# Two activation halves in one product for the units ahead of the state-space convolution, and zero-padded stick-breaking keys

**Profile.** The page is one execution under the profiler, slowest core; times in us unless marked ns, Lnnn a source line. Parts: engine busy times, 40 slices in busy tenths (PEclk is TensorE's granted clock), DMA queues, the critical chain, the costliest instruction groups (busy, mean ns, idle before and its releaser), DMA issues. The chain is left out here.

```text
span 1266.2 us, 18491 instructions
## 1 busy us (share of the span) xinstructions
PE 1246.8 (98%) x7610; PEld 1108.8 (88%) x7610; DVE 927.3 (73%) x1279; ACT 682.6 (54%) x870; POOL 76.4 (6%) x93
## 2 busy tenths in 40 slices
PE   9999999999999999999999999999999999999997
PEld 8878999989988888889998888888888988988886
DVE  6565857775456666666997998788878868788877
ACT  6545353443553444455776656466665574566652
POOL 2000000101000000000002331100000000000000
PEclk9999999999999999999999999999999999999999
DMA  9664645655534556646656654655554744555560
GB/s 293 213 179 133 185 149 173 221 188 199 184 100 166 182 187 197 196 141 201 186 178 205 205 192 150 201 198 195 177 193 137 230 133 133 200 191 182 193 199 34
DMA packets 162404, 227.98 MB, mean 180 GB/s; under 512 B 7661, under 2 KB 123633, under 8 KB 162192
## 3 DMA queue, kind: packets, MB, share of 16 engines
q1 hardware_dynamic: 159200, 216.68, 53.1%
q0 software_dynamic: 2816, 9.52, 2.4%
q10 hardware_dynamic: 304, 0.59, 0.1%
HBM read 225.68 MB, written 1.10 MB: 179 GB/s over the span
## 5 line engine op out<-in xcount | busy, mean ns | idle before, releaser
L1281 DVE TENSOR_TENSOR wlo<-raw,whi 128x2048 fp32r<-128x2048 f32 (+2 forms) x186 | 417.2, 2255 | 116.5 <-ACT whi L817 114.8
L817 ACT ACTIVATE whi<-raw 128x2048 fp32r<-128x2048 f32 (+3 forms) x185 | 346.0, 1883 | 18.6 <-DMA raw<-in_w_xkv 6.5
L2091 PE MATMUL psum<-h_both,whi 128*128 128x512 f32 x714 | 254.7, 396 | 0.0
L2090 PE MATMUL psum<-h_both,wlo 128*128 128x256 f32 x714 | 199.4, 279 | 0.3 <-DVE h_both L1326 0.3
L2059 PE MATMUL psum<-h_both,whi 128*128 128x256 f32 x688 | 195.9, 285 | 0.0
L2061 PE MATMUL psum<-h_both,wlo 128*128 128x256 f32 x688 | 194.6, 283 | 0.0
L2060 PE MATMUL psum<-h_both,whi 128*128 128x256 f32 x688 | 194.6, 283 | 0.0
L2059 PE MATMUL psum<-whi,r_hi 128*128 128x512 f32 x446 | 176.6, 396 | 1.0 <-DVE arena L1630 0.7
L2061 PE MATMUL psum<-whi,r_lo 128*128 128x512 f32 x446 | 173.9, 390 | 0.0
L2060 PE MATMUL psum<-wlo,r_hi 128*128 128x512 f32 x446 | 173.7, 390 | 0.0
L2091 PEld LDWEIGHTS psum<-h_both,whi 128*128 128x128 f32 x714 | 134.0, 188 | 27.5
(11 more groups left out here) (345 smaller groups left out, 1865.8 us busy)
## 6 DMA issues: line engine op xcount, KB each, us to landing
raw<-in_ffn_up SPq DMA_DIRECT2D x44, 1024.0 KB, 5.1
raw<-in_w_in SPq DMA_DIRECT2D x31, 1024.0 KB, 5.9
raw<-in_ssd_in_proj SPq DMA_DIRECT2D x22, 1024.0 KB, 5.4
raw<-in_ffn_down SPq DMA_DIRECT2D x22, 1024.0 KB, 4.9
raw<-in_w_up SPq DMA_DIRECT2D x16, 1024.0 KB, 5.5
raw<-in_w_down SPq DMA_DIRECT2D x16, 1024.0 KB, 5.0
raw<-in_w_xkv SPq DMA_DIRECT2D x8, 1024.0 KB, 5.4
raw<-in_ssd_out_proj SPq DMA_DIRECT2D x8, 1024.0 KB, 5.1
```

The costliest lines, as they stand in the source:

```text
L817: A(whi[u % SLOTS][:, 0:kt * n], raw[u % SLOTS][:, 0:kt * n], ACT.Copy).then_inc(hi_split, 1)
L1281: V.tensor_tensor(wlo[s][:, 0:kt * n], raw[s][:, 0:kt * n], whi[s][:, 0:kt * n].bitcast(F32), ALU.subtract).then_inc(lo_split, 1)
L2090: M(b[:, 0:T], w_lo_k, h_hi[:, k, :], start=False, stop=False)
L2091: return M(b[:, :], w_hi_k, h_both[:, :, k, :], start=False, stop=k == kt - 1)
```

**Starting point.**

- median of three runs: 1267.89 us (1267.83 to 1268.09)
- the profiled execution's own time: 1267.97 us
- its span: 1266.2 us
- granted TensorE clock: 0.998 of full speed
- TensorE busy: 1246.8 us, 98%
- VectorE busy: 927.3 us, 73%
- ScalarE busy: 682.6 us, 54%
- 595 to 677 us: TensorE, VectorE, ScalarE busy: 81.77, 71.65, 57.32 us of 82.00
- 48 products of 256 columns (starts 599.57 to 605.33 us): 5.76 us
- six pairs of 512 and 256 columns elsewhere in the kernel (434.93 to 437.05 us): 2.12 us

**Computes.**

```python
def stick_breaking_attention(q, k, v):        # 8 heads of 64, blocks of 128 tokens
    z = jnp.einsum('bhtd,bhsd->bhts', qb, kb).astype(jnp.float32) * scale
    ...

def ssd_mixer(x, in_proj, conv_w, conv_b, ...):
    zxbcdt = x @ in_proj                      # 256 x 1024 times 1024 x 6176
    z = zxbcdt[..., :SSD_D_INNER]
    xbc = zxbcdt[..., SSD_D_INNER:SSD_D_INNER + SSD_CONV_DIM]
    ...
    xbc = jax.nn.silu(causal_depthwise_conv(xbc, conv_w, conv_b))   # 4 taps
    ...                                       # then the scan, chunk by chunk
```

**Patch.** The units m = 2 to 14 form both halves of the activations (`h_both`) in one product of 512 columns: columns 0 to 255 of a bank hold the product with the high part, 256 to 511 that with the low part. A unit takes two banks, and units alternate between two pairs of banks. ScalarE copies the lower halves of both banks into the padded tile (`low_copy`), VectorE adds the upper ones (`add_halves`), and ScalarE's identities read the padded tile. The keys of the stick-breaking attention are held twice, each time with zeros in the partitions of the other head, and the score products read all 128 partitions.

```diff
+def conv_pair(m):
+    return 2 * ((m + 1) % 2)
...
-            p.gemm(("bc", j), ("bc", j))
+            for c in range(2):
+                p.gemm(("bc", j, c), ("bc", j), conv_pair(m) + c)
...
-                    copy_bank(dst[:, 2 * j:2 * j + 2, :], (name, j), pair)
+                    if name == "sq":
+                        copy_bank(sqT[:, 2 * j:2 * j + 2, :], (name, j), pair)
+                    else:
+                        b = wait_bank(act, (name, j))
+                        A(skT[0][0:64, 2 * j:2 * j + 2, :], pair(b)[0:64], ACT.Copy)
+                        A(skT[1][64:P, 2 * j:2 * j + 2, :], pair(b)[64:P], ACT.Copy).then_inc(drained[use[(name, j)][0]], 1)
...
             for m in range(16):
+                if m == 1:
+                    hi()
                 if 2 <= m < 15:
-                    hi()
+                    ssd_silu(m - 1)
+                    keys = ...
+                    act.wait_ge(s_silu, m - 1)
+                    low_copy(spad[m % 2][:, :, 3:3 + T], keys)
+                    for key in keys:
+                        wait_drained(act, key)
+                    for ct in range(2):
+                        ins = A(scv[m % 2][:, ct, :], spad[m % 2][:, ct, 3:3 + T], ACT.Identity, scale=..., bias=...)
+                    ins.then_inc(conv_begun, 1)
+                    if m < 14:
+                        hi()
+                    if m >= 10:
+                        xs_copy(m - 10)
+                    continue
...
+            V.memset(skT[0][64:P, :, :], 0.0).then_inc(sk_zeroed, 1)
+            V.memset(skT[1][0:64, :, :], 0.0).then_inc(sk_zeroed, 1)
...
             for m in range(16):                      # VectorE
-                if 2 <= m < 15:
-                    lo()
...
-                wait_drained(dve, key)
+                if 2 <= m < 15:
+                    add_halves(spad[m % 2], 3, [key + (c,) for c in range(2)])
+                    lo()
+                    dve.wait_ge(conv_begun, m - 1)
+                else:
+                    wait_drained(dve, key)
                 for tap in (2, 1, 0):
...
-                    M(b[:, 0:T], skT[r, hd, 0:P], sqT[r, hd, :], start=True, stop=True)
-                    M(b[:, T:TRI], skT[r, hd, P:T], sqT[r, hd, P:T], start=True, stop=True).then_inc(fill(("z", k)), 1)
+                    M(b[:, 0:T], keys[:, hd, 0:P], sqT[:, hd, :], start=True, stop=True)
+                    M(b[:, T:TRI], keys[:, hd, P:T], sqT[:, hd, P:T], start=True, stop=True).then_inc(fill(("z", k)), 1)
...
-                    b_unit(at[("bc", j)], h_hi, h_lo, one(("bc", j)), ready=...)
+                    both_unit(at[("bc", j)], [("bc", j, c) for c in range(2)], ready=...)
...
-                b_unit(at[("xc", j)], h_hi, h_lo, one(("xc", j)), between=...)
+                if j < 7:
+                    both_unit(at[("xc", j)], [("xc", j, c) for c in range(2)], between=between)
+                else:
+                    b_unit(at[("xc", j)], h_hi, h_lo, one(("xc", j)), between=between)
```

More of the change, by code:

```diff
@@ L355, in plan @@
         p.unit(("xc", j), w_ssd, 0, KD, INNER + 256 * j, 256)
-        p.gemm(("xc", j), ("xc", j))
+        if j < 7:
+            for c in range(2):
+                p.gemm(("xc", j, c), ("xc", j), conv_pair(8 + j) + c)
+        else:
+            p.gemm(("xc", j), ("xc", j), conv_pair(8 + j))
         if j >= 1:
@@ L527, in build @@
         row_ret = room(2688, MIX)
-        sqT, skT, svN = room(3200, 4, T), room(4224, 4, T), room(5248, NT, MIX)
+        sqT, svN = room(3200, 4, T), room(5248, NT, MIX)
+        skT = [room(4224, 4, T), room(9344, 4, T)]
         rN = [room(6272 + 1024 * r, NT, MIX) for r in range(4)]
@@ L609, in build @@
         s_conv, s_silu, xdt_ready, s_w, ssd_y, y_done = (sem(n) for n in ("s_conv", "s_silu", "xdt_ready", "s_w", "ssd_y", "y_done"))
-        z_tanh = sem("z_tanh")
+        conv_begun = sem("conv_begun")
+        z_tanh, sk_zeroed = sem("z_tanh"), sem("sk_zeroed")
         lat_ready, q_roped, m_max, m_exp, m_p, m_o = (sem(n) for n in ("lat_ready", "q_roped", "m_max", "m_exp", "m_p", "m_o"))
@@ L871, in _ @@
             hi()
-            for name, dst in (("sq", sqT), ("sk", skT)):
+            for name in ("sq", "sk"):
                 for j in range(2):
                     hi()
-                    copy_bank(dst[:, 2 * j:2 * j + 2, :], (name, j), pair)
+                    if name == "sq":
[4 more added lines that the diff above has]
+                        A(skT[1][64:P, 2 * j:2 * j + 2, :], pair(b)[64:P], ACT.Copy).then_inc(drained[use[(name, j)][0]], 1)
                     if (name, j) == ("sk", 1):
@@ L1058, in _ @@
             for m in range(16):
+                if m == 1:
+                    hi()
                 if 2 <= m < 15:
-                    hi()
+                    ssd_silu(m - 1)
+                    keys = [(("bc", BC_ORDER[m], c) if m < 8 else ("xc", m - 8, c)) for c in range(2)]
+                    tile = 16 + 2 * BC_ORDER[m] if m < 8 else 2 * (m - 8)
+                    act.wait_ge(s_silu, m - 1)
[3 more added lines that the diff above has]
+                    for ct in range(2):
+                        ins = A(scv[m % 2][:, ct, :], spad[m % 2][:, ct, 3:3 + T], ACT.Identity, scale=pv[:, 96 + tile + ct:97 + tile + ct],
+                                bias=pv[:, 520 + tile + ct:521 + tile + ct])
+                    ins.then_inc(conv_begun, 1)
[4 more added lines that the diff above has]
+                    continue
                 key = ("bc", BC_ORDER[m]) if m < 8 else ("xc", m - 8)
@@ L2091, in both, with both_unit @@
                 return M(b[:, :], w_hi_k, h_both[:, :, k, :], start=False, stop=k == kt - 1)
-            def both_unit(u, keys, between=None):
+            def both_unit(u, keys, between=None, ready=None):
                 w_hi, w_lo, kt, _ = weights(u)
@@ L2100, in both_unit @@
                     for k in range(kt):
+                        if ready is not None and c == 0:
+                            ready(k)
                         cs = slice(P * c, P * c + P)
@@ L2288, in _ @@
                             wait_drained(pe, (name, j))
+                    pe.wait_ge(sk_zeroed, 2)
                 if k < SB_HEADS:
                     b = claim(("z", k))
-                    hd, r = k // 2, slice(64 * (k % 2), 64 * (k % 2) + 64)
-                    M(b[:, 0:T], skT[r, hd, 0:P], sqT[r, hd, :], start=True, stop=True)
-                    M(b[:, T:TRI], skT[r, hd, P:T], sqT[r, hd, P:T], start=True, stop=True).then_inc(fill(("z", k)), 1)
+                    hd, keys = k // 2, skT[k % 2]
+                    M(b[:, 0:T], keys[:, hd, 0:P], sqT[:, hd, :], start=True, stop=True)
+                    M(b[:, T:TRI], keys[:, hd, P:T], sqT[:, hd, P:T], start=True, stop=True).then_inc(fill(("z", k)), 1)
                 if 1 <= k <= SB_HEADS:
@@ L2611, in _ @@
                 if m >= 2:
-                    b_unit(at[("bc", j)], h_hi, h_lo, one(("bc", j)), ready=(lambda k: second_block() if k == 3 else None) if m == 2 else None)
+                    both_unit(at[("bc", j)], [("bc", j, c) for c in range(2)], ready=(lambda k: second_block() if k == 3 else None) if m == 2 else None)
                 if m == 4:
@@ L2636, in _ @@
             for j in range(8):
-                b_unit(at[("xc", j)], h_hi, h_lo, one(("xc", j)),
-                       between=(lambda c: xs_transpose(j - 2) if c == 1 else None) if j >= 2 else None)
+                between = (lambda c: xs_transpose(j - 2) if c == 1 else None) if j >= 2 else None
+                if j < 7:
+                    both_unit(at[("xc", j)], [("xc", j, c) for c in range(2)], between=between)
+                else:
+                    b_unit(at[("xc", j)], h_hi, h_lo, one(("xc", j)), between=between)
             xs_transpose(6)
```

**Estimate beforehand.** The prediction took the hand-over loop between VectorE and ScalarE to decide, at 6.83 us a turn: 1267.9 + 19.4 for the delay - 0.8 for the keys = 1286.5 us, range 1280.5 to 1290.

**Outcome.** New time over old: 1.0164, so slower.

| | before | after |
|---|---|---|
| median | 1267.88 us (6 runs) | 1288.22 us (1287.34 to 1291.23, 6 runs) |
| ratio | 1 | 1.0164 (95% interval 1.0153 to 1.0174) |
| span of the profiled execution | 1266.2 us | 1286.0 us |
| granted TensorE clock | 0.998 | 0.995 |
| TensorE busy | 1246.8 us | 1249.1 us |

The account below looks back on a forecast made before the run.

Parts of the forecast that it names:

- The length of the turn: VectorE's round with ScalarE per unit ahead of the convolution: nothing overlaps, so 6.83 us a turn instead of 4.83.
- The delay of the last unit's steps: Last unit's convolution steps: after thirteen turns of 6.83 us they begin at 693.8 instead of 674.44 us, 19.4 us later.
- That the delay reaches the end: Scan's first head needs those steps and TensorE has hardly any slack there, so the 19.4 us reach the kernel's end.
- The zero-padded keys: Score products of the stick-breaking attention: zero-padded keys may save about 0.1 us a head, 0.8 us in all.
- The clock: From the last unit's steps to the scan's first head: the prediction had no term for a slower TensorE clock.
- The saving of the wider products: TensorE in 13 units of 16: 512 and 256 column pairs instead of three 256 column products save 1.4 us.

**Why the prediction was right, and which of its steps missed.**

The main cause of the 20.3 us is the loop between VectorE and ScalarE in the units ahead of the convolution. VectorE's turn per unit grew from 4.83 to 6.76 us, above the 5.76 us that TensorE had needed for a unit, so TensorE came to wait for VectorE. From the second unit's convolution steps to the last unit's the stage took 93.91 us instead of 74.22. Most of that is the order on ScalarE: the copy of the lower halves, which VectorE's additions need, stands behind the silu of the unit before, which waits for VectorE's steps. With nothing changed but the copy put ahead of the silu the kernel took 1273.7 us instead of 1288.22.

- **The length of the turn.** The prediction added up silu, copy, additions, weight split and steps, with nothing overlapping, to 6.83 us; measured was 6.76. It held.
- **The delay of the last unit's steps.** It was put at 19.4 us, with the start of the stage unmoved. Measured from the stage's own start it was 19.7 us. The sum held, in part by luck: thirteen turns of 6.76 us are 0.9 us less than thirteen of 6.83, and the last of them was 1.2 us longer than the others, as its six steps took 3.90 us instead of 2.71. Why they did is not shown.
- **That the delay reaches the end.** The scan's first head began 19.3 us later than before, and the span was 19.8 us longer. It held; nothing behind the stage took it back.
- **The zero-padded keys.** This term was mis-sized: the prediction put it at 0.1 us a head, 0.8 us in all. The score products with 64 partitions cost 0.35 us a head more than with 128, and the kernel before with the zero-padded keys alone took 1265.72 us instead of 1267.9: 2.2 us less. Of the 0.35 us only 0.08 lie ahead of the score products, which is the size that the prediction allowed for; 0.17 lie behind them and 0.10 within them.
- **The clock.** This step was missing: the prediction took the way from the last unit's steps to the scan's first head as unchanged, and it grew from 9.1 to 11.0 us. The delayed silu leaves TensorE idle for 4.44 us ahead of the scan, and behind that wait the granted clock was 0.50, until 696 us. With 18 products without use put into the wait, the clock stayed at 1.00 and the kernel took 1285.87 us, 2.35 us less than with the change. The Trainium skill, TensorE: Matmul & The Clock Gate, section What's actually happening, has 1.2 GHz as the state of an idle TensorE and 2.4 GHz as that of a busy one; the trace agrees, with 0.50 and 1.00.
- **The saving of the wider products.** The prediction put it at 1.4 us and left it out of its sum, since TensorE would not be the engine that decides. TensorE does wait for VectorE with the change, as it said, but the size was too small. Half a unit takes 2.80 us (starts 612.82 to 621.23 us with the copy first) instead of 2.88, which is 2.1 us in 13 units, and with a unit's transposes the distance is 6.04 instead of 6.19 us. This is a spacing in the traces; no run measured it as time of the kernel.

The two misses that bear on the sum nearly cancel: 1267.9 + 19.7 - 2.2 + 2.35 = 1287.8, where the prediction had 1267.9 + 19.4 - 0.8 = 1286.5 and 1288.2 was measured. That its sum lay so near is in part luck.

The additions themselves are the smaller cause. With their columns cut from 256 to 16 (the rest left out of the sum) and the order left as it is, the kernel took 1280.92 us: 7.3 us less, for a turn of 6.27 us. With the copy first and the additions cut it took 1270.74 us, where 14.5 + 7.3 us less would have been 1266.4: once the turn is under TensorE's time for a unit, a shorter one is worth less. It is still worth something (1273.7 to 1270.74), since VectorE begins the additions of the first such unit 8.7 us after TensorE has finished it, and only a turn well under TensorE's 5.6 us takes enough of that lag back before the first transpose needs a silu: with the copy first alone (5.48 us) TensorE waited 2.44 us there, with both (4.99 us) not at all, though there a slow clock early in the stage had also held TensorE back by 1.4 us.

TensorE's waits for banks, 6.4 us in the list of waits, are not a cause. They only pass on the length of the loop: with three pairs of banks instead of two they were gone and the kernel took 1288.55 us, the same; TensorE waited for the weight split and for the silu instead.

What is left with the copy first and the additions cut is 5.0 us more than with the zero-padded keys alone, and is in part open. The trace names 3.0 us of waits for the banks of the first two units, which the new map gives to unit 3, and 1.4 us of slow clock behind the longer of these waits (half a unit of 4.21 us instead of 2.81). But TensorE should also have saved the 2.1 us of the wider products, so some 2.7 us stay open; up to 1.0 us of them may be the last unit's six steps, which took 3.77 us instead of 2.72.

**What to carry to other kernels.**

Where two engines hand a tile back and forth, write down the whole round, with every instruction that stands ahead of the one that is needed in its engine's own order, and compare its length with the time of the busiest engine; here an order of two instructions on ScalarE was worth 14.5 us. A list of waits names the last link and not the loop: see whether the wait moves elsewhere before a buffer is added for it. A wait of some microseconds on TensorE can cost more than its own length, since a slow clock behind it has to be paid as well: 2.35 us behind one wait here.

**What the runs showed of the hardware that was not expected.**

- Score products of 64 partitions among products of 128 cost 0.35 us more per head than with the other 64 partitions filled with zeros (1.16 against 0.81 us), though they have the same columns; the two memsets of the zeros take 0.91 us each on VectorE.
- Waits of 0.6 to 1.4 us in each unit, and a first one of 2.47 us, left TensorE's granted clock at 1.00 on the mean of 588 to 640 us with the change. Behind another wait, of 2.44 us with the copy first, the mean was 0.66 over 5 us, and behind the one of 4.44 us it was 0.50 over more than 5 us. With the copy first and the additions cut, that first wait was again 2.47 us, and the clock behind it was 0.50 from 598 to 600 us. So the length of a wait alone does not tell. Products of 512 columns then came every 0.43 us instead of 0.23.
